# Merged key and token chunks, low parts on one engine, and a new order of weight blocks ahead of the expert gathers

### Which function is being tuned?

```python
a = rmsnorm(h, norm1_w)
mq, mk, mv, mo, rq, rk, rv, rg, gates = split(a @ w_in)
y = concat([head_norm(sigmoid(mo) * mlstm(mq, mk, mv, gates)) * m_norm_w,
            silu(rg) * head_norm(retention(rot(rq), rot(rk), rv)) * r_norm_w])
h = h + y @ w_out
x = rmsnorm(h, norm2_w)
s = (x @ w_query) . sub_keys               # 8 heads, 2 sides, 128 keys each
eidx, top = top-16 of the 16 x 16 sums of both sides' top-16
act = gelu(w_down[eidx] . x)               # 16 experts for each head and token
h = h + sum(softmax(top) * act * w_up[eidx])
out = rmsnorm(h, final_norm_w)
```

### What does the change do?

1. The host packs key weights and the first token columns into one array; eight transfers on SyncE's queue, one for each chunk, replace five on SyncE's queue and five on ScalarE's. The raw chunk gets a buffer of its own (`A_R5`), no longer under its low parts.
2. The low part of the key weights moves from GpSimd to VectorE, and TensorE takes it before the low part of the tokens. The gate products of the first columns go behind all chunks.
3. Value weights and output weights swap slots and order: values are loaded before output weights, the second-half expert query weights (`B_PB`) go to slots 0 to 7 and wait for the output gates (`o_done`), no longer for `v_done`.
4. The ring of gather places leaves region `A_R1`: two places on the token rows (open at `px_done`, all weighted tokens), four at `v_done`, four at `wo_done`.
5. Wave 2's weighted tokens, values, own rows and expert query go before the loop over the 64 experts on every engine. Some small pieces (`row_roots(1)`, `forget_logs(0)`, `sum_gates(0)`) go later in their engine's order, and small tables share semaphores.

```diff
-ROW_PLACES = ([A_R1 + 8192 * n for n in range(4)] + [A_R6 + 8192 * n for n in range(2)]
-              + [A_R4 + 8192 * n for n in range(4)])
-FIRST_PLACES, EARLY_PLACES, RING_FULL = 4, 6, 12
+ROW_PLACES = ([A_R6 + 8192 * n for n in range(2)] + [A_R4 + 8192 * n for n in range(4)]
+              + [A_R3 + 8192 * n for n in range(4)])
+TOKEN_PLACES, VALUE_PLACES = 2, 6
...
 def place_of(n):
-    if n < RING_FULL:
-        return n % EARLY_PLACES
-    return (n - RING_FULL + EARLY_PLACES) % len(ROW_PLACES)
+    return n % len(ROW_PLACES)
...
 # SyncE
-            load_chunks(0, 1)
...
+            for k in range(KD):
+                sp.dma_start(chunk_raw[:, k, :], key_chunks[k, :, :]).then_inc(chunk_loaded[CHUNK_SEM[k]], 16)
...
             sp.wait_ge(q_done, 1)
             for b in range(B_O, B_V):
                 load_block(b)
+            for b in range(B_V, B_V + 4):
+                load_block(b)
             sp.wait_ge(qp_done, 4)
-            for b in range(B_WO, B_PA):
+            for b in range(B_V + 4, B_WO):
                 load_block(b)
             sp.wait_ge(rs_done, WAVES)
             sp.wait_ge(xs_lo, 1)
             sp.wait_ge(xs_hi, 2)
             sp.wait_ge(g_up, 2)
-            for b in range(B_V, B_WO):
+            for b in range(B_WO, B_PA):
                 load_block(b)
...
             sp.wait_ge(s_done, WAVES)
             for b in range(B_PA, B_PB):
                 load_block(b)
-            sp.wait_ge(v_done, 2 * WAVES)
+            sp.wait_ge(o_done, WAVES)
             for b in range(B_PB, B_END):
                 load_block(b)
 # GpSimd
-            for k in range(KD):
-                pool.wait_ge(wk_hi, k + 1)
-                nc.gpsimd.tensor_tensor(wk_l[:, k, :], wk_raw[:, k, :], wk_h[:, k, :].bitcast(F32), ALU.subtract).then_inc(wk_lo, 1)
...
-                if n == FIRST_PLACES:
+                if n == 0:
                     pool.wait_ge(px_done, 4 * WAVES)
-                if n == RING_FULL:
+                if n == TOKEN_PLACES:
+                    pool.wait_ge(v_done, 2 * WAVES)
+                if n == VALUE_PLACES:
                     pool.wait_ge(wo_done, WAVES)
 # VectorE
             def chunk(k):
+                dve.wait_ge(wk_hi, k + 1)
+                nc.vector.tensor_tensor(wk_l[:, k, :], wk_raw[:, k, :], wk_h[:, k, :].bitcast(F32), ALU.subtract).then_inc(wk_lo, 1)
                 dve.wait_ge(xa_hi, k + 1)
...
+            head_outputs(1)
+            turned_outputs(1)
             for n in range(GATHERS):
                 dot(n)
                 if n == 0:
-                    head_outputs(1)
-                    turned_outputs(1)
-                if n == 1:
                     gain_own(1)
                     turned_own(1)
 # TensorE
             weighted_tokens(1, 0, 0, 2)
             turn_own(0)
-            weighted_tokens(1, 0, 2, 3)
-            first_queries(0)
+            weighted_tokens(1, 0, 2)
+            weighted_tokens(1, 1)
+            own_queries(0, range(4))
+            weighted_tokens(1, 2)
+            own_queries(0, range(4, KD))
+            queries_turned(0)
             key_scores(0, 1)
-            weighted_tokens(1, 0, 3)
+            weighted_tokens(1, 3)
             join_squares(0)
-            for k in range(1, 5):
-                weighted_tokens(1, k)
+            weighted_tokens(1, 4)
             own_twice(0)
             for k in range(5, KD):
                 weighted_tokens(1, k)
             pe.wait_ge(dup_ready, 2)
             for k in range(KD):
                 head_values(1, k)
-            start_sum(0)
-            add_expert(0)
             turn_outputs(1)
             residual(1)
             project_out(1)
-            add_expert(1)
             turn_own(1)
             join_squares(1)
             own_twice(1)
+            start_sum(0)
             start_sum(1)
             first_queries(1)
             key_scores(1, 1)
-            for n in range(2, GATHERS):
+            for n in range(GATHERS):
```

More of the change, by code:

```diff
@@ L58 @@
 SLOT_OF = ([(s, 0) for s in range(8)] + [(16 + s, 0) for s in range(4)] + [(s, 1) for s in range(8)]
-           + [(8 + s, 0) for s in range(8)] + [(16 + s, int(s < 4)) for s in range(8)]
-           + [(24 + s, 0) for s in range(8)] + [(8 + s, 1) for s in range(8)])
+           + [(20 + s, 0) for s in range(4)] + [(16 + s, 1) for s in range(4)] + [(8 + s, 0) for s in range(8)]
+           + [(24 + s, 0) for s in range(8)] + [(s, 2) for s in range(8)])
 assert len(SLOT_OF) == B_END
@@ L93 @@
 A_END = A_R7 + 34816
-ROW_PLACES = ([A_R1 + 8192 * n for n in range(4)] + [A_R6 + 8192 * n for n in range(2)]
-              + [A_R4 + 8192 * n for n in range(4)])
-FIRST_PLACES, EARLY_PLACES, RING_FULL = 4, 6, 12
+ROW_PLACES = ([A_R6 + 8192 * n for n in range(2)] + [A_R4 + 8192 * n for n in range(4)]
+              + [A_R3 + 8192 * n for n in range(4)])
+TOKEN_PLACES, VALUE_PLACES = 2, 6
+WK_COLS = RH * P
+CHUNK_COLS = WK_COLS + NA
 WAVE_OF, HALF_OF = [0, 1, 0, 1], [0, 0, 1, 1]
@@ L116, in slot_at, with mixer_peer_kernel @@
     return A_R1 + 4096 * s
-def mixer_peer_kernel(nc, x_first, x_second, x_small, x_rows, x_own, x_own_turned, wk_chunks, w_blocks, w_gates, vecs_in, consts_in,
+def mixer_peer_kernel(nc, key_chunks, x_second, x_small, x_rows, x_own, x_own_turned, w_blocks, w_gates, vecs_in, consts_in,
                       decay_in, cut_u, cut_b, rope_in, own_rope_in, keys_in, gain2_in, final_gain, w_experts, out):
@@ L148, in mixer_peer_kernel @@
         r_bc = place("r_bc", A_RBC, [P, TOK])
-        xa_raw = place("xa_raw", A_R7, [P, KD, NA])
+        chunk_raw = place("chunk_raw", A_R5, [P, KD, CHUNK_COLS])
+        wk_raw, xa_raw = chunk_raw[:, :, 0:WK_COLS], chunk_raw[:, :, WK_COLS:CHUNK_COLS]
         xa_l = place("xa_l", A_R7, [P, KD, NA], F32R)
@@ L156, in mixer_peer_kernel @@
         wk_h = place("wk_h", A_R4, [P, KD, RH * P], F32R)
-        wk_raw = place("wk_raw", A_R4 + 16384, [P, KD, RH * P])
         wk_l = place("wk_l", A_R4 + 16384, [P, KD, RH * P], F32R)
@@ L171, in mixer_peer_kernel @@
         xs_raw = place("xs_raw", A_R3 + 26880, [SMALL, D])
+        junk2 = place("junk2", A_R3 + 26880, [P, D])
         junk0 = place("junk0", A_PMR, [P, WAVES, QUARTER])
@@ L235, in mixer_peer_kernel @@
         g_row = lambda k: vecs[:, V_GAIN + k:V_GAIN + k + 1]
[L237 to L240, removed]
+        first_loaded, wg_loaded, own_loaded, rope_loaded, turned_loaded, tables_loaded, last_half, late_loaded, stored = (
+            sem(n) for n in ("first_loaded", "wg_loaded", "own_loaded", "rope_loaded", "turned_loaded", "tables_loaded", "last_half", "late_loaded", "stored"))
+        chunk_loaded = [sem(f"chunk_loaded{n}") for n in range(7)]
+        CHUNK_SEM, CHUNK_COUNT = [0, 1, 2, 3, 4, 5, 6, 6], [16] * 6 + [32] * 2
         second_loaded = [sem(f"second_loaded{n}") for n in range(2)]
@@ L306, in load_block @@
                 sp.dma_start(wb[:, s, :], w_blocks[b, :, :]).then_inc(w_loaded[s], 16)
-            def load_chunks(k, n):
-                sp.dma_start(xa_raw[:, k:k + n, :], x_first[:, k:k + n, :]).then_inc(chunk_loaded[CHUNK_SEM[k]], 16)
             def load_rows(t):
                 sp.dma_start(xr[:, t, :], x_rows[t, :, :]).then_inc(x_loaded[t // 2], 16)
-            load_chunks(0, 1)
-            sp.dma_start(vecs[:, :], vecs_in).then_inc(first_loaded, 16)
-            load_chunks(1, 1)
-            load_chunks(2, 2)
+            for k in range(KD):
+                sp.dma_start(chunk_raw[:, k, :], key_chunks[k, :, :]).then_inc(chunk_loaded[CHUNK_SEM[k]], 16)
             sp.dma_start(wg[:, :, :], w_gates).then_inc(wg_loaded, 16)
-            load_chunks(4, 2)
-            load_chunks(6, 2)
             for n in range(2):
@@ L329, in _ @@
             load_rows(1)
-            sp.dma_start(xo[:, :, :], x_own_turned).then_inc(xo_loaded, 16)
+            sp.dma_start(xo[:, :, :], x_own_turned).then_inc(turned_loaded, 16)
+            sp.dma_start(own_rope[:, :, :], own_rope_in).then_inc(turned_loaded, 16)
             for b in range(B_Q, B_MK):
                 load_block(b)
-            sp.dma_start(own_rope[:, :, :], own_rope_in).then_inc(turn_loaded, 16)
             sp.wait_ge(kb_done, 2)
@@ L337, in _ @@
                 load_block(b)
-            sp.dma_start(gu[CUT_ROWS, :], cut_u).then_inc(cut_loaded, 16)
-            sp.dma_start(gb[CUT_ROWS, :], cut_b).then_inc(cut_loaded, 16)
+            sp.dma_start(gu[CUT_ROWS, :], cut_u).then_inc(tables_loaded, 16)
+            sp.dma_start(gb[CUT_ROWS, :], cut_b).then_inc(tables_loaded, 16)
+            sp.dma_start(decay[:, :], decay_in).then_inc(tables_loaded, 16)
             load_rows(2)
             load_rows(3)
-            sp.dma_start(decay[:, :], decay_in).then_inc(table_loaded, 16)
             sp.wait_ge(q_done, 1)
@@ L374, in _ @@
         def _(pool):
-            for k in range(KD):
-                pool.wait_ge(wk_hi, k + 1)
```

(85 more changed lines are left out.)

### What does the profiler show before the change?

The page is one execution under the profiler, slowest core; times in us unless marked ns, Lnnn a source line. Parts: engine busy times, 40 slices in busy tenths (PEclk is TensorE's granted clock), DMA queues, the critical chain, the costliest instruction groups (busy, mean ns, idle before and its releaser), DMA issues.

```text
span 348.0 us, 5428 instructions; the slowest of 8 cores (343.0 to 348.0 us)
## 1 busy us (share of the span) xinstructions
PE 206.4 (59%) x2174; PEld 125.6 (36%) x2174; DVE 181.2 (52%) x443; ACT 113.5 (33%) x297; POOL 89.9 (26%) x83
## 2 busy tenths in 40 slices
PE   2799989999797998833223642457324333333233
PEld 2699645886555884710000520034000000100001
DVE  1499894635242815495333469453795433443341
ACT  2575437222021244643312121622225212521213
POOL 1460000101000331147223242352426433441000
PEclk9999999999999999995555595558555555555555
DMA  7999899999992199999999999999999999999980
GB/s 170 325 291 328 270 295 334 331 335 329 301 315 93 33 280 311 328 349 328 339 324 338 340 326 319 336 327 329 344 332 338 337 341 330 335 314 339 332 300 16
DMA packets 21314, 104.25 MB, mean 300 GB/s; under 512 B 2504, under 2 KB 3912, under 8 KB 13224
## 3 DMA queue, kind: packets, MB, share of 16 engines
q0 software_dynamic: 9360, 67.11, 58.2%
q1 hardware_dynamic: 11208, 34.69, 31.0%
q10 hardware_dynamic: 720, 2.10, 2.2%
HBM read 103.63 MB, written 0.26 MB: 299 GB/s over the span
## 4 chain that ended last, share of the span: by engine, by line
DMA 56%; PE 17%; SPq 9%; DVE 8%; ACT 5%; issue 3%; POOL 1%; POOLq 0%; DVEq 0%
DMA rows<-in_w_experts,eidx 37%; DMA rows<-in_w_experts,half_idx 8%; SPq L306 7%; DMA wb<-in_w_blocks 5%; PE ps L1219 4%; PE ps L1033 3%; DMA xa_raw<-in_x_first 3%; DVE rows L966 3%; DMA xr<-in_x_rows 3%; PE ps L1054 3%; PE ps L1325 2%; PE ps L1277 1%; SPq L356 1%; POOL rows L404 1%; PE ps L1256 1%
## 5 line engine op out<-in xcount | busy, mean ns | idle before, releaser
L1325 PE MATMUL ps<-rows,diag 128*32 128x256 f32 x512 | 62.6, 584 | 115.7 <-ACT diag L614 115.4
L966 DVE SCALAR_TENSOR_TENSOR rows<-rows,hgd 128x1024 f32<-128x1024 f32 x64 | 78.1, 1224 | 89.6 <-DMA rows<-in_w_experts,eidx 89.4
L404 POOL DMA_INDIRECT rows<-in_w_experts,eidx x63 | 72.6, 1152 | 156.2 <-PE ps L1325 108.1
L1325 PEld LDWEIGHTS ps<-rows,diag 128*32 128x32 f32 x512 | 12.7, 134 | 162.3 <-ACT diag L614 161.3
L609 ACT ACTIVATE acts<-dots,stat 128x1 f32<-128x1 f32 x64 | 18.8, 294 | 130.2 <-DVE rows L966 130.1
L1219 PE MATMUL ps<-pt,xr 128*128 128x256 f32 x96 | 23.3, 379 | 0.0
L614 ACT ACTIVATE diag<-gmask,acts 128x32 f32<-128x32 f32 x64 | 20.6, 321 | 2.1
L1277 PE MATMUL ps<-wb,hg_t 128*32 128x128 f32 x512 | 19.5, 321 | 1.3 <-DMA wb<-in_w_blocks 1.3
L1277 PEld LDWEIGHTS ps<-wb,hg_t 128*32 128x32 f32 x512 | 17.6, 133 | 4.2 <-DMA wb<-in_w_blocks 1.8
L1219 PEld LDWEIGHTS ps<-pt,xr 128*128 128x128 f32 x96 | 16.9, 190 | 1.9
L690 DVE SCALAR_TENSOR_TENSOR xa_l<-xa_raw,vecs,xa_h 128x288 fp32r<-128x288 f32 x8 | 10.8, 1393 | 11.1 <-ACT xa_h L429 11.1
(11 more groups left out here) (234 smaller groups left out, 366.7 us busy)
## 6 DMA issues: line engine op xcount, KB each, us to landing
wb<-in_w_blocks SPq DMA_DIRECT2D x52, 512.0 KB, 17.9
xr<-in_x_rows SPq DMA_DIRECT2D x4, 512.0 KB, 11.7
wk_raw<-in_wk_chunks ACTq DMA_DIRECT2D x3, 512.0 KB, 11.6
xb_raw<-in_x_second SPq DMA_DIRECT2D x2, 512.0 KB, 15.8
rows<-in_w_experts,eidx POOLq DMA_INDIRECT x63, 27.6
xa_raw<-in_x_first SPq DMA_DIRECT2D x3, 288.0 KB, 13.2
rope<-in_rope SPq DMA_DIRECT2D x1, 544.0 KB, 17.2
wk_raw<-in_wk_chunks ACTq DMA_DIRECT2D x2, 256.0 KB, 4.4
```

Of the source, the lines that this page charges most:

```text
L404: nc.gpsimd.indirect_dma_start(out=rows[j][:, :, :].rearrange("p a d -> p (a d)"), out_offset=None, in_=w_experts, in_offset=bass.Indirect ...
L966: nc.vector.scalar_tensor_tensor(rows[j][:, 0, :], rows[j][:, 0, :], 1.0, hgd[w][:, :], ALU.mult, ALU.mult, accum_out=dots[:, u, k:k + 1]) ...
L1325: ins = nc.tensor.matmul(ps[tile32(a), w, 0:QUARTER], diag[:, n % DRING, :], rows[place_of(n)][:, 1, a * QUARTER:(a + 1) * QUARTER], start ...
```

### What were the times without the change?

| | before |
|---|---|
| time, median of 3 | 348.96 us |
| profiled execution, span of its slowest core | 348.0 us (all cores 343.0 to 348.0) |
| bytes over the span | 104.25 MB, mean 300 GB/s |
| of these, expert gathers | 67.11 MB |
| busy share TensorE, VectorE, ScalarE, GpSimd | 59%, 52%, 33%, 26% |
| chain that ended last | DMA 56%, TensorE 17%, SyncE's queue 9%, VectorE 8%, ScalarE 5% |

### What did the forecast say?

The prediction took the HBM stream to bound the kernel, so idle transfer time counts. From 348.96 us it took 7.5 for the filled hole and 2.5 for the opening, giving 339 us, range 333 to 345.

### Did it help?

Faster: a run takes 1.5% less time than it did.

The changed kernel takes 341.31 us (median of 4 runs, 341.2 to 341.8) against 348.74 us before: ratio 0.9848, 95% interval 0.9811 to 0.9886. The medians are 7.4 us apart; the middle of the ratio is worth 5.3 us. The forecast was 339 us in 333 to 345. It is faster, clear of noise, and by less than 2% in the middle, where the forecast had given 0.72 to more than 2%.

What follows compares the result with a forecast made beforehand.

Steps and rivals of the forecast that it cites:

- the opening: Start of the kernel, loading of token and key-weight chunks and their low parts: said to add 2 to 3 us of gain.
- The bound by the stream: Whole kernel: the HBM stream bounds it, gather stage at 330 GB/s, so only time without transfer and bytes left behind count.
- The filled hole: Ahead of the expert gathers: second-half query blocks fill the idle queues, effective gather start 133 becomes 125.5 us, gaining 7.5 us.
- Keys finish earlier, and what follows moves with them: Opening: both low parts on VectorE cost about 1.2 us a chunk, so keys end earlier and later work follows.
- The places that open late: Gather ring: places waiting for values and projection should open before the first two gathers, 6.4 us, are drained, or nearly.
- The slower case, 354 us, with both low parts at their old pace: Low parts keep 1.4 us, opening loses 3 us, first gather near 130, 4 us more idle: 354 us.

### Why the prediction stayed in its range and missed its largest term

**The measured outcome and its main cause.** The kernel moves the same 104.25 MB before and after, and the DMA engines are busy nearly all the time outside one hole of some 13 us ahead of the expert gathers. The change gains by filling that hole with 12.5 us of expert query blocks, and gives most of it back, because the first gather now waits for the last weighted tokens of wave 2 and is issued at 125.3 us instead of 116.7 (medians of the cores; 125.1 and 115.3 when both kernels were traced on one chip). The hole was moved, not closed. Traced on one chip, the transfer time lost from 100 to 130 us, against a stream at 337 GB/s, is 14.1 us before and 12.0 us after. With the query blocks alone made to wait for the values again, it was 25.9 us and the kernel took 1.0245 of the time before, instead of 0.985. The other part is the opening: in the first 100 us the lost transfer time fell from 9.2 to 6.5 us. Its share of the gain is known only roughly. With the opening of before put back, the changed kernel took 0.994 of the time before, but some cores of that chip ran TensorE at 0.81 ahead of the gathers, and on another chip with such cores the changed kernel unedited took 0.995. In the traces, putting the old opening back cost 1.6 us of transfer in the first 50 us and made the first gather 2 to 3 us later.

**The total: in the range by the range's width.** The forecast's terms add up to 10 us less, and the range of 333 to 345 us takes in anything from 4 to 16 us. The medians are 7.4 us apart, the ratio is worth 5.3, and it says 1.5% where more than 2% was held most likely.

**The bound by the stream: right.** The forecast said that only idle transfer time counts. On one chip the lost time falls by 4.1 us in the account and the median core by 4.8 (342.8 to 338.0); 0.7 us is not placed. In the first pair of traces the gather stage seemed faster after (339 against 334 GB/s); on one chip it is 335 to 337 and 337 to 338, worth half a microsecond, so the rest was not the change's.

**The filled hole, said to give 7.5 us: the step that failed; it gave 2.** The forecast set the first gather at 123.4 us by adding 14 us of work to the 109.4 us at which the last block of the first expert queries had arrived, and its data at 125.5; with the opening's 2.5 us taken off as well, the first gather would have gone out at about 121 us. On the slowest core it went out at 126.6. The 14 us held: from the end of the first queries, 112.5 us, to the first gather it was 14.1. The base didn't. TensorE was no longer waiting for that block: it was late by its own chain and ended the queries 3.1 us after the forecast's base, 2.3 us later than it had ended them before. And the filling was taken to last from about 107 us, where the hole had begun, to 120; the blocks were through at 116, because the stream had come forward by some 3 us in its first 100. An earlier stream ahead of a start that another engine sets only widens the hole, so the opening's gain and the filling were counted side by side, as if both could be kept.

**"Keys finish earlier, and what follows moves with them": half right.** They finish 4.3 us earlier in the first pair of traces and 3.4 on one chip. The low part of the tokens fell from 1393 to 514 ns on VectorE once GpSimd no longer ran the weights' low part beside it, and the weights' part takes 690 ns there; the estimate was 1.2 us for both, measured 1.2. The Trainium skill, GPSIMD Engine Reference, Specifications, says that GpSimd shares its SBUF interfaces with VectorE, with contention for VectorE instructions that read two SBUF inputs; by that rule this is what should be seen, and the trace agrees (both operands of that instruction lie in SBUF). In the kernel before itself, the same instruction on the second column part, 256 columns with GpSimd idle, took 469 ns, and with the old opening put back the 288 columns took 1399 ns again. But 20 us later the lead was gone. The inverse roots of two token rows had been moved on ScalarE behind the last high part of the projected queries, so TensorE stood idle 3.4 of the 10 us from 50 to 60, and then ran at a mean granted clock of 0.71 from 60 to 70 us on the slowest core, where it had been 1.0. That move stood in the description of the change, and the forecast gave it no price. With the roots put between the two high parts and nothing else changed, the idle time was 0.6 us, the clock 1.0, the first gather went out at 122.0 instead of 126.3 us and the cores of the die at full clock ended 3.8 us earlier (335.4 against 339.2, medians over all runs). Part of that is the wait and part the clock: with the same 3.4 us of idle time, the cores of another trace whose clock stayed at 1.0 issued the first gather at 123.3 and 124.1 us, and those at 0.72 at 126.3 to 126.5.

**The places that open late: right, small.** The two places ahead of the values cover 6.4 us; 130 to 160 us lost 1.3 us of transfer instead of 0.1. Taking 1.7 us of doubling out of TensorE's path to the first gather, on top of the roots, made the same cores 2.2 us shorter over all runs (333.1 us). In the one traced run, the longest of its five on that die (335.6), the first gather came 0.7 us earlier and the third, which waits for the values, did not move.

**The slower case, 354 us, with both low parts at their old pace: did not come**, as its premise (both low parts at 1.4 us) did not hold: they took 690 and 514 ns.

### What carries over to other kernels?

Work moved into a hole pays only what the next stage doesn't give back: before pricing it, ask which event ends the hole after the change, and follow that event's chain back to its own engine, not to the transfer that used to release it. When that start is set by another engine, what speeds the stream alone ahead of it only widens the hole, while idle time on that engine counts even 60 us earlier: here 2.8 us less of it, and the clock that came with it, moved the first gather by 4.3 us and the end by 3.8. A small helper whose place in an engine's order is changed deserves a line in the sum.

### What did the runs show of the hardware?

- TensorE's granted clock has a level between full and half: in several calls some cores show 0.81 from about 100 us on. Core 2 of the kernel with the old opening shows 0.81 in every 5 us stretch from 105 to 135 us, with TensorE busy 4.4 to 5.0 us of each. GpSimd's wait from the selection table to the first gather, all TensorE's chain, is 42.05 to 42.08 us on the eight cores of the changed kernel's first trace, all at 1.0 from 80 us on, and 46.3 to 46.5 us on cores at 0.81. The Trainium skill, TensorE: Matmul & The Clock Gate, Seeing it yourself, describes a peak-current limiter that takes a whole die to 13/16 of the clock, 1.95 GHz. 13/16 is 0.8125, so the level agrees. The whole die does not: with the old opening cores 2, 3, 6 and 7 fell while cores 0, 1, 4 and 5, as busy, stayed at 1.0, and in the changed kernel's first trace no core fell.
- The changed kernel is the more sensitive to it: with a mean clock of 0.79 from 100 to 125 us the kernel before issued its first gather at 116.6 and 116.7 us, against 114.4 to 116.7 on the other cores, while the changed one, with a mean of 0.89 to 0.90, went from 125.1 to 128.0 us to 129.5 to 131.0.
- The gather stage's rate differs between chips and calls with one pattern of transfers, 332 to 339 GB/s a core from 160 to 320 us, so the rates of two traces are compared only within one call.
